# Key normalisations merged and gathered rows stored contiguously in the compression stage

**Profile.** How to read it: one execution, slowest core, us unless ns; L and a number is a source line. 1 busy time by engine, 2 the same in 40 slices (tenths; PEclk the granted TensorE clock), 3 DMA queues, 4 the chain that set the end, 5 groups by cost and what they waited for, 6 DMA issues and landing times.

```text
span 907.5 us, 13290 instructions
## 1 busy us (share of the span) xinstructions
PE 877.2 (97%) x5378; PEld 758.6 (84%) x5378; DVE 468.5 (52%) x671; ACT 423.4 (47%) x574; POOL 687.4 (76%) x395
## 2 busy tenths in 40 slices
PE   7999999999999999999999899999999999999998
PEld 5798876897799999998888688777678899999996
DVE  3578644244336322334788799857974432223333
ACT  4773347463263433333673456246345463444430
POOL 3799357778459999999898677840608979999882
PEclk9999999999999999999999999999999999999999
DMA  8785344346135566654754524530205446665531
GB/s 305 273 274 195 117 139 139 119 139 228 67 122 186 189 213 200 207 204 151 267 189 140 201 85 162 174 129 1 94 1 184 148 145 206 203 213 201 188 136 47
DMA packets 65795, 149.29 MB, mean 165 GB/s; under 512 B 4912, under 2 KB 10192, under 8 KB 65616
## 3 DMA queue, kind: packets, MB, share of 16 engines
q1 hardware_dynamic: 65744, 148.59, 49.0%
HBM read 147.53 MB, written 1.05 MB: 164 GB/s over the span
## 4 chain that ended last, share of the span: by engine, by line
PE 72%; DVE 13%; POOL 5%; ACT 3%; DMA 3%; issue 2%; SPq 0%; DVEq 0%; ACTq 0%
PE ps L1667 62%; POOL w_lo L643 5%; PE ps L1842 3%; PE ps L1816 2%; DMA raw<-in_w_in 2%; PE ps L1828 1%; PE ps L1754 1%; DVE xn L1387 1%; DVE arena L1394 1%; DVE arena L1184 1%; DVE arena L1389 1%; ACT w_hi L683 1%; DMA arena<-in_xT 1%; DVE arena L1054 1%; DVE xn L1556 1%
## 5 line engine op out<-in xcount | busy, mean ns | idle before, releaser
L643 POOL TENSOR_TENSOR w_lo<-raw,w_hi 128x512 fp32r<-128x512 f32 (+2 forms) x370 | 675.6, 1865 | 165.4 <-ACT w_hi L683 157.8
L683 ACT ACTIVATE w_hi<-raw 128x1024 fp32r<-128x1024 f32 (+1 forms) x192 | 247.0, 1327 | 268.3 <-PE ps L1667 137.7
L1667 PE MATMUL ps<-w_hi,x_hi 128*128 128x512 f32 (+1 forms) x672 | 267.1, 397 | 2.6 <-POOL w_lo L643 1.5
L1667 PE MATMUL ps<-w_hi,x_lo 128*128 128x512 f32 (+1 forms) x672 | 261.0, 388 | 0.0
L1667 PE MATMUL ps<-w_lo,x_hi 128*128 128x512 f32 (+1 forms) x672 | 260.7, 388 | 0.0
L1667 PE MATMUL ps<-x_hi,w_hi 128*128 128x256 f32 x704 | 201.0, 286 | 0.6 <-DVE arena L1035 0.6
L1667 PE MATMUL ps<-x_hi,w_lo 128*128 128x256 f32 x704 | 199.2, 283 | 0.0
L1667 PE MATMUL ps<-x_lo,w_hi 128*128 128x256 f32 x704 | 199.2, 283 | 0.0
L1667 PEld LDWEIGHTS ps<-w_hi,x_hi 128*128 128x128 f32 x672 | 126.7, 188 | 35.0 <-issue 7.6
L1667 PEld LDWEIGHTS ps<-w_hi,x_lo 128*128 128x128 f32 x672 | 126.5, 188 | 26.4
L1667 PEld LDWEIGHTS ps<-w_lo,x_hi 128*128 128x128 f32 x672 | 126.9, 189 | 23.3
(11 more groups left out here) (258 smaller groups left out, 788.0 us busy)
## 6 DMA issues: line engine op xcount, KB each, us to landing
raw<-in_w_in SPq DMA_DIRECT2D x35, 1024.0 KB, 5.3
raw<-in_w_up SPq DMA_DIRECT2D x32, 1024.0 KB, 5.4
raw<-in_w_down SPq DMA_DIRECT2D x32, 1024.0 KB, 4.8
raw<-in_w_xkv SPq DMA_DIRECT2D x8, 1024.0 KB, 5.1
raw<-in_w_out SPq DMA_DIRECT2D x8, 1024.0 KB, 4.9
raw<-in_w_xq SPq DMA_DIRECT2D x4, 1024.0 KB, 5.1
raw<-in_w_xo SPq DMA_DIRECT2D x4, 1024.0 KB, 4.9
raw<-in_w_o_a SPq DMA_DIRECT2D x3, 1024.0 KB, 4.8
```

The lines of the kernel that those rows point to most:

```text
L643: x = nc.gpsimd.tensor_tensor(LO[s % 2][:, 2048 * q + d0:2048 * q + d1], RAW[n % 3][:, d0:d1], HI[s % 2][:, 2048 * q + d0:2048 * q + d1].b ...
L683: nc.scalar.activation(HI[s % 2][:, 2048 * q + c0:2048 * q + c1], RAW[n % 3][:, c0:c1], ACT.Copy).then_inc(hi_done, 1)
L1667: last = T.matmul(dst, l, r, start=start and i == 0, stop=stop and i == 2, skip_group_check=w_stationary)
```

**Old kernel.**

- time, median of 3: 907.1 us (906.73 to 908.7)
- the profiled execution: its time, its span: 909.25 us, 907.5 us
- TensorE matmul, weight load: 877.2 us (97%), 758.6 us (84%)
- VectorE, ScalarE, GpSimd: 468.5 us (52%), 423.4 us (47%), 687.4 us (76%)
- chain that ended last, by engine: TensorE 72%, VectorE 13%, GpSimd 5%, ScalarE 3%, DMA 3%

**Reference program.**

```python
u = _rmsnorm(h, norm1_g_2) @ w_in_2        # split into q, k_cmp, v_cmp, k_slc, v_slc, k_win, ...
k_slc = _rope(_rmsnorm(k_slc, k_norm_slc_2), t)     # per head of 64, 3 heads
k_win = _rope(_rmsnorm(k_win, k_norm_win_2), t)
kc = _compress(k_cmp, ...)                 # the same for v_cmp
def _compress(kv, pos_emb, w1, w2):        # blocks of 32 rows, stride 16: 15 blocks of each of 3 heads
    blocks = kv[:, idx] + pos_emb[None, None, :, None, :]
    blocks = transpose(blocks, (0, 1, 3, 2, 4)).reshape(B, n_cmp, G, 32 * 64)
    return gelu(blocks @ w1) @ w2
```

**Modification.** The two key normalisations become one function, `key_norms`. ScalarE squares both key blocks ahead of strip IN2+5 and takes both roots in one go, behind that strip's first half. GpSimd builds the third rotary table one strip earlier. The copy to `hrow` now stands ahead of `u2_evac(4)`. `kcx` has another layout, in which the 64 gathered columns of a product lie side by side; in the one before they are 16 apart.

```diff
-        kc2 = kcx[:, 256:1792]
+        kcg = kcx[:, 0:1152].rearrange("p (w c) -> p w c", c=144)
...
-        TABLES_AT = {IN2: (0, 1), IN2 + 5: (2,), IN2 + 7: (3, 4)}
+        TABLES_AT = {IN2: (0, 1), IN2 + 4: (2,), IN2 + 7: (3, 4)}
...
             hi(IN2 + 4)
-            hi(IN2 + 5)
             act.wait_ge(evac_done, strips[IN2 + 3]["evac"])
             head_squares(1, KS, 3)
-            head_roots(1, 3)
             head_squares(2, KW, 3)
-            head_roots(2, 3)
+            hi(IN2 + 5, 0)
+            head_roots(2, 6, 2)
+            hi(IN2 + 5, 1)
             hi(IN2 + 6)
...
+            def key_norms():
+
+                dve.wait_ge(tables_ready, 3)
+                vb = sqb[:, 0:768]
+                va = ta.rearrange("p (a c) -> p a c", c=384)[:, 0:4:3, :]
+                views = []
+                for b, col in ((0, KS), (1, KW)):
+                    T1, T2 = T12[(1 + b) % 2]
+                    x = u2[:, :, col:col + 192].rearrange("p t (m c) -> p t m c", c=HD)
+                    a4, b4 = (v.rearrange("p (t m c) -> p t m c", t=NT, c=HD)
+                              for v in (va[:, b, :], vb[:, 384 * b:384 * b + 384]))
+                    views.append((x, a4, b4, T2.rearrange("p (t c) -> p t c", t=NT)))
+                    V.tensor_tensor(a4, x, bc(T1.rearrange("p (t c) -> p t c", t=NT).unsqueeze(2),
+                                              [P, NT, 3, HD]), ALU.mult).then_inc(dve_step, 1)
+                chain[0] += 2
+                dve.wait_ge(hn_sq, 3)
+                V.tensor_reduce(ss_h[:, 0:12], vb.rearrange("p (s c) -> p s c", c=HD), AX.X, ALU.add).then_inc(hn_ss, 2)
...
+                link(V.tensor_tensor(va, va, vb.rearrange("p (a c) -> p a c", c=384), ALU.add))
+                dve.wait_ge(hn_y0, 3)
+                newton(rs_h[:, 0:12], ss_h[:, 0:12], y0_h[:, 0:12], HD)
+                for b, (x, a4, b4, t2c) in enumerate(views):
+                    r = rs_h[:, 6 * b:6 * b + 6].rearrange("p (t m) -> p t m", t=NT).unsqueeze(3)
+                    for o in dup_views(kdup[b]):
+                        V.tensor_tensor(o, a4, bc(r, [P, NT, 3, HD]), ALU.mult).then_inc(dve_step, 1)
...
+                signal(hn_done, 2)
...
                 for x in range(2):
-                    rows = src[64 * x:64 * x + 64]
-                    V.tensor_copy(dst[0:64, :, x, :], rows)
-                    last = V.tensor_copy(dst[64:128, :, x, 0:S - 1], rows[:, :, 1:S])
+                    c = 16 * (2 * p0 + x + 1)
+                    dst = kcg[:, :, c:c + 32 * n].rearrange("p w (i r) -> p i w r", r=32)[:, :, :, 0:16]
+                    for z in range(2):
+                        last = V.tensor_copy(dst[64 * z:64 * z + 64], src[64 * x:64 * x + 64, :, :, :, z])
...
-            head_norm(1, KS, 3, dup_views(kdup[0]))
-            head_norm(2, KW, 3, dup_views(kdup[1]))
-            u2_evac(4)
+            key_norms()
 
             tb_take(lambda src: V.tensor_copy(hrow, src[:, 0:256]))
             signal(kc_ready, 1)
+            u2_evac(4)
...
-                    c = 1024 * kv + 16 * (k // 8) + 2 * (k % 8)
-                    last = T.matmul(dst[64 * kv:64 * kv + 64, 0:256], kcx[:, c:c + 1009:16], w1[kv][k],
+                    c = 144 * (k % 8) + 64 * kv + k // 8
+                    last = T.matmul(dst[64 * kv:64 * kv + 64, 0:256], kcx[:, c:c + 64], w1[kv][k],
```

More of the change, by code:

```diff
@@ L864, in head_squares, with head_roots @@
             def head_squares(i, col, heads):
-                v = sqb[:, 0:128 * heads].rearrange("p (t c) -> p t c", t=NT)
+                c = 384 * (i == 2)
+                v = sqb[:, c:c + 128 * heads].rearrange("p (t c) -> p t c", t=NT)
                 if i:
-                    act.wait_ge(hn_done, i)
+                    act.wait_ge(hn_done, 1 if i == 2 else i)
                 nc.scalar.activation(v, u2[:, :, col:col + 64 * heads], ACT.Square).then_inc(hn_sq, 1)
-            def head_roots(i, heads):
+            def head_roots(i, heads, n=1):
                 act.wait_ge(hn_ss, i + 1)
@@ L875, in head_roots @@
                 link(nc.scalar.activation(y0_h[:, 0:m], ss_h[:, 0:m], ACT.Ln, scale=1.0 / HD, bias=eps))
-                nc.scalar.activation(y0_h[:, 0:m], y0_h[:, 0:m], ACT.Exp, scale=-0.5).then_inc(hn_y0, 1)
+                nc.scalar.activation(y0_h[:, 0:m], y0_h[:, 0:m], ACT.Exp, scale=-0.5).then_inc(hn_y0, n)
             hi(IN2 + 3, 1)
@@ L1282, in _ @@
             fill_lo()
-            V.memset(kcx[:, 0:256], 0.0)
-            V.memset(kcx[:, 1792:2304], 0.0)
+            V.memset(kcg[:, :, 0:16], 0.0)
+            V.memset(kcg[:, :, 112:144], 0.0)
             residual(15, gbuf[1])
@@ L1402, in dup_views @@
                 return [v[:, :, :, 0, :], v[:, :, :, 1, :]]
+            def key_norms():
[14 more added lines that the diff above has]
+                V.tensor_reduce(ss_h[:, 0:12], vb.rearrange("p (s c) -> p s c", c=HD), AX.X, ALU.add).then_inc(hn_ss, 2)
+                dve.wait_ge(hn_ss, 3)
+                for x, a4, b4, t2c in views:
+                    for z in range(2):
+                        V.tensor_tensor(b4[:, :, :, 32 * z:32 * z + 32], x[:, :, :, 32 - 32 * z:64 - 32 * z],
+                                        bc(t2c[:, :, 32 * z:32 * z + 32].unsqueeze(2), [P, NT, 3, 32]),
+                                        ALU.mult).then_inc(dve_step, 1)
+                chain[0] += 4
+                dve.wait_ge(dve_step, chain[0])
+                link(V.tensor_tensor(va, va, vb.rearrange("p (a c) -> p a c", c=384), ALU.add))
[5 more added lines that the diff above has]
+                        V.tensor_tensor(o, a4, bc(r, [P, NT, 3, HD]), ALU.mult).then_inc(dve_step, 1)
+                chain[0] += 4
+                dve.wait_ge(dve_step, chain[0])
+                signal(hn_done, 2)
             u2_evac(0)
@@ L1411, in _ @@
             u2_evac(3)
-            pos = [kcx[:, c:c + 32].rearrange("p (y z) -> p y z", z=2)[:, :, 0] for c in (0, 1792)]
             dve.wait_ge(tb_done, tb[0] + 1)
             src = bank(tb_at(tb[0]))
-            V.tensor_copy(pos[0], src[:, 0:16])
-            V.tensor_copy(pos[1], src[:, 16:32]).then_inc(tb_evac, 1)
+            V.tensor_copy(kcg[:, :, 0:2], src[:, 0:16].rearrange("p (b w) -> p w b", b=2))
+            V.tensor_copy(kcg[:, :, 112:114], src[:, 16:32].rearrange("p (b w) -> p w b", b=2)).then_inc(tb_evac, 1)
             tb[0] += 1
@@ L1420, in _ @@
                 dve.wait_ge(tb_done, tb[0] + 1)
-                src = bank(tb_at(tb[0]))[:, 0:S * n].rearrange("p (i u) -> p i u", u=S)
-                dst = kc2[:, 512 * p0:512 * p0 + 512 * n].rearrange("p (i x u) -> p i x u", x=2, u=S)
+                src = bank(tb_at(tb[0]))[:, 0:S * n].rearrange("p (i b w z) -> p i w b z", b=16, w=8, z=2)
                 for x in range(2):
-                    rows = src[64 * x:64 * x + 64]
-                    V.tensor_copy(dst[0:64, :, x, :], rows)
-                    last = V.tensor_copy(dst[64:128, :, x, 0:S - 1], rows[:, :, 1:S])
+                    c = 16 * (2 * p0 + x + 1)
+                    dst = kcg[:, :, c:c + 32 * n].rearrange("p w (i r) -> p i w r", r=32)[:, :, :, 0:16]
+                    for z in range(2):
+                        last = V.tensor_copy(dst[64 * z:64 * z + 64], src[64 * x:64 * x + 64, :, :, :, z])
                 last.then_inc(tb_evac, 1)
```

**Forecast.** TensorE was taken to bound the kernel (97% busy). 5.7 us of wait and lost clock, less 1.2 us for the early table, gave 4.5 us off: 902.7 us, range 900.6 to 906.8.

**Effect.** The kernel needs nearly the same time, 0.23% less.

The kernel after takes 905.53 us (median of 20 runs, 904.8 to 908.03), the kernel before 907.39 us beside it (20 runs, 905.58 to 909.29). The ratio is 0.9977, interval 0.9969 to 0.9984: 1.9 to 2.1 us faster. The forecast was 4.5 us.

The account below looks back on a forecast made before the run.

Parts of the forecast that it names:

- That the wait would go: After strip IN2+5's first half: product rows copied near 506, before TensorE asks at about 507, so both losses go.
- What the wait was worth: Behind strip IN2+5's first half: 3.99 us of wait plus about 1.7 us of lower clock, together 5.7 us.
- What the early table costs: Strip IN2+4: GpSimd waits for the first normalisation; low half 2 to 3 us late, TensorE feels 1 to 1.5 us.
- How long the merged normalisations take: On VectorE, both key normalisations: 14 to 15 us in place of 19.0, some of it still slowed by GpSimd.
- The contiguous layout: Products reading `kcx`: counted as nothing, because they stream as many columns as before.

**Why the gain came, and why it was half of what was forecast.**

**The cause.** TensorE used to wait for the copied product rows after the first half of strip IN2+5 and no longer does; in the traces that is where the whole gain arises. In a second trace of before, and in one with the wait filled with idle products, the wait was 2.8 to 2.9 us. A new wait of 1.44 us at strip IN2+4, by which strip IN2+5 starts 1.6 us later, gives more than half of it back. The net is about 1.2 us. In those executions of before in which the clock fell behind the wait, 1.6 us more are saved. The 20 runs of before fall into two halves, ten from 905.6 to 907.1 us (middle 906.5) and ten from 907.7 to 909.3 us (middle 908.2); the kernel after, at 905.5 us, is 1.0 and 2.7 us under them. That they differ by the clock is supported by two things. The kernel before with 20 idle products in the wait had its rows no earlier, but a granted clock of 1.00 instead of 0.55 behind it, and took 906.62 us beside 908.05, close to the faster half. And of 53 further runs of before, the nine fastest have a mean granted clock of 0.996 or more, 39 of the other 44 one of 0.994 or less. For the 20 runs themselves no clock is on record.

**That the wait would go: right.** The prediction took it that TensorE's only long stop was for the rows, and that the merge and the swap would bring them by about 506, before they were asked for. They were copied by 503.8 and asked for at 508.8.

**What the wait was worth: this step failed.** The prediction counted 5.7 us, a wait of 3.99 us and 1.7 us of lower clock, from one trace, as if every execution lost them. The traced execution took 909.25 us, almost 2 us over the median of before, and the table of times showed that. A second trace of the same kernel had 2.77 us of wait, and by its rows the difference came from a weight half that landed 1.6 us sooner, so that one small VectorE operation no longer ran beside GpSimd (0.17 in place of 1.13 us). The clock loss itself was sized well: the second half of the strip took 7.24 and 7.25 us in the two traces of before and 5.64 us in that of after. But by their times about half of the 20 runs of before did not have it. With 2.8 us of wait, 0.8 us of clock (half of 1.6) and the 1.6 us by which strip IN2+5 starts later, the same sum gives an estimate of 2.0 us; 1.9 were measured. On another chip 14 of 18 runs of before took 907.5 us or more; there the full 1.6 us of clock gives an estimate of 2.8 us, and 2.7 were measured. A small slip beside it: 907.1 less 4.5 is 902.6 us, not 902.7.

**What the early table costs: nearly right.** Forecast were a stop of GpSimd for the first normalisation and 1 to 1.5 us at TensorE. GpSimd stopped 2.32 us and TensorE 1.44 us. With the table alone put back where it was, the kernel took 903.8 us. By the start of strip IN2+5 the cost was 1.6 us, where the forecast sum had 1.2.

**How long the merged normalisations take: too long, without effect.** Forecast 14 to 15 us, measured 10.4 us in place of 19.0. More than half of what was saved was no arithmetic: in the kernel before VectorE stood 2.6 us for the squares and 1.2 us for the second roots, and its small operations ran beside GpSimd. The rows lay ready from 503.8 and were asked for at 508.8, so anything faster than the forecast was slack.

**The contiguous layout: nothing, as forecast.** The compression's products take 7.1 us on TensorE in the traces of both kernels, although each weight load became shorter (below). It also makes VectorE's copies into that layout shorter, 2.95 us in place of 4.5, as they move half as many elements; VectorE then waits 4.05 us for TensorE, so none of it arrives. The layout was not run by itself.

**What the parts are worth.** The kernel before with only the swap of two copies took 905.8 us, within half a microsecond of the whole change. With only the first squares moved ahead of the weight halves on ScalarE its median was 903.7 us (three of its twelve runs took about 909 us, one far more), and TensorE did not wait at all. These were other sets of runs than the 20 of the result. The traces can be compared without that: from the transposes ahead of strip IN2+4, where TensorE has met nothing of the change yet, to the end of the span, one execution each, they take

| kernel | us |
|---|---|
| before, first and second trace | 426.1, 424.8 |
| before, wait filled with idle products | 423.1 |
| before, only the copies swapped | 422.1 |
| the whole change, first and second trace | 421.8, 421.9 |
| before, only the first squares early | 420.2 |
| the whole change, third table at its old place | 420.2 |

So the merge was not needed, and the change as made gains 1.6 us less than it could, because of one table.

**What stays open.** No execution of before from the faster half was traced, so whether its wait was a little shorter or just as long isn't known. The second is possible: at another place of this kernel waits of the same length, 1.3 to 1.4 us, were followed by the lower clock in two traces and by the full clock in six (below). On this the page "TensorE: Matmul & The Clock Gate" of the Trainium skill (section What's actually happening) says that the watch on activity runs freely, not tied to the kernel, so that one kernel meets it at another point from run to run. The two halves of the times agree with that; the traces don't prove it.

**What to carry to other kernels.**

- Before a wait is priced from a trace, set the traced execution's own time beside the median and look whether the runs lie in groups. The trace here was 2 us over the median and held about 2 us that the median doesn't, and the fall of the clock behind the wait was, by the times, in only a part of the executions.
- Ask first what stands in front of the short operation that everyone waits for. Here half a microsecond of squares stood behind a transfer; moving it alone took 4.7 us off the median (903.74 beside 908.47 us), more than the whole change with its merged function.
- Work moved earlier on an in-order engine can meet a signal that isn't there yet. The engine then stands ahead of work that others need sooner; place it behind that work.

**What the runs showed of the hardware.**

The clock's fall behind a short wait did not follow from the wait's length alone. Waits of 1.44 us (at strip IN2+4) and 1.48 us (after the first half of strip IN2+5) were followed by a full clock, and waits of 2.77 and 3.99 us both by the lower of the two levels, 1.2 GHz, and a loss of 1.6 us. With twenty small products of zeros in the wait, 2.36 us in the trace, the clock stayed at 2.4 GHz. But some 40 us later, behind another strip, TensorE waits for VectorE 1.32 to 1.40 us in all eight traces. In six the granted clock stays at 1.00; in two it is 0.50 in the 2.0 us behind the wait. Here is one of these two (idle products in the earlier wait), then the second trace of before, each with the busy time behind the wait (length, busy us of PE, clock, DMA share, GB/s):

```profile
551.54 1.54 PE L2084 MATMUL ps<-cst,arena 128*128 128x128 f32 x6 [1.33 <-DVE arena L1515]
551.50:553.50 2.00, 1.96 (x9) 0.50 0.00 0
```

```profile
553.14 0.88 PE L2081 MATMUL ps<-cst,arena 128*128 128x128 f32 x6 [1.34 <-DVE arena L1515]
553.10:555.10 2.00, 1.85 (x15) 1.00 0.00 0
```

In both, TensorE was busy for the whole 4.0 us ahead of the wait. Nor does a fall always cost time: the next strip starts 1.3 us later behind these transposes, but from them to the end of the span both traces take 353.3 to 353.4 us, and a later wait of 0.92 us is gone from the first.

On TensorE the layout changed the weight loads and nothing else. The loads of the compression's products before and after, by line (duration in ns: min, median, max, then first and last start):

```profile
L2035 PEld LDWEIGHTS ps<-arena x40: 185/190/224, 494.5 to 500.2; 128*64 128x64 f32 x40
```

```profile
L2070 PEld LDWEIGHTS ps<-arena x40: 132/137/137, 496.2 to 501.9; 128*64 128x64 f32 x40
```

With columns 16 elements apart a load of 64 columns took 190 ns, side by side 137 ns. The products (379 ns each in both, a pair every 0.21 us) hide either. The page "SBUF — State Buffer" of the Trainium skill (section Specifications (TRN2)) says that SBUF has lines of 16 bytes, that full bandwidth needs two hits on a line, and that each cross to a new line costs; the 64-byte steps before and the 4-byte steps after agree with that.
